# A hybrid decoder layer on eight cores: a denominator in PSUM bank 7, the merge stage's loads moved among the last head's transposes, and the first gate addition inside the normalisation

## The chip, the cores and the metric

The kernel runs on all 8 cores of one Trainium2 chip. Each core computes one of the 8 sequences of the batch with the same program, and no core waits for another. The metric is the device time of the slowest core in microseconds (us). Before the change three executions took 3749.03 us in the median (3746.41 to 3753.11). The profile comes from one more execution, on its slowest core, core 0.

The engines are PE (matrix products), DVE (vector), ACT (activations), POOL (GpSimd) and SP (here only a queue of transfers). PE writes its products into eight banks of PSUM, each 128 partitions by 512 float32, from which only ACT and DVE read. SP, ACT and POOL each issue transfers (DMA) in their own order.

## The reference

A token mixer and a SwiGLU, each between two RMS norms, added to the residual stream. S = 2048 tokens, D = 2048, eight stick-breaking (SB) heads and eight forgetting (FX) heads of 128, D_FF = 5632.

```python
u = rms_norm(x, norm_mix_pre)
q_sb, k_sb, v_sb, q_fx, k_fx, v_fx, f_logit, g_sb, g_fx = split(u @ w_in)
# stick-breaking: A[t,s] = sigmoid(z_ts) * prod_{s<j<t} (1 - sigmoid(z_tj)), s < t
# forgetting: softmax of z + cum[t] - cum[s], s <= t, cum = cumulative log forget gate
merged = sigmoid(g_sb) * (o_sb @ w_branch_sb) + sigmoid(g_fx) * (o_fx @ w_branch_fox)
h = x + rms_norm(merged @ w_out, norm_mix_post)
u2 = rms_norm(h, norm_ffn_pre)
out = h + rms_norm((silu(u2 @ w_gate) * (u2 @ w_up)) @ w_down, norm_ffn_post)
```

## The kernel before

Everything is kept transposed: channels on the partitions, tokens along the free dimension, in four chunks of 512 tokens. Weights come as float32 and are cast to bf16 on the way in by POOL's transfers. Every operation is recorded in program order into the list of its engine, with the waits that its tiles need (`op`, `group`, lines 131 to 141); the helper that issues them is line 84, so every row of the profile says L84 and tiles tell the operations apart. An engine works through its list in order.

**Prologue (lines 688 to 737).** A chunk `t` of x is loaded (`xs`), squared on ACT, summed over channels by PE into bank 7, and normalised on DVE: `norm_x(t, c)` for its 16 channel blocks `c` gives `uT`. The first head's k, q and v of a chunk are projected from `uT` (`proj_parts(0)`, three tiles of 16 products in four parts each); a tile takes the next bank of the list `pb` (line 392) and is read out by ACT. Then the first ten pairs of gate tiles are computed with seven half products each instead of eight (`gsteps`): products `p1` and `p2` need only raw weights (`graw`) and the two halves of `uT`; `p1` is copied to `gx` by ACT, DVE adds `p2` to it (`gadd`), ACT takes the sigmoid and stores it. `p6`, `p7` and `p5` need sums of weights (`gs`, `comb_run`) and differences of `uT` (`gT`, `tsum`), made on DVE. Before the change DVE's list is: 16 `norm_x` of chunk 1, eight `tsum`, the `gadd`, four of `comb_run`. PE's list is `p1`, `p2`, then the k, q and v tiles of chunk 1, then `p6`.

**Heads (lines 874 to 1131).** Sixteen heads run in turn, SB and FX alternating; each head's loop over key blocks is interleaved with the projection of the next head and with gate tiles as filler (`Filler`). Late parts are put on a list with a due time (`steps.after(us, f)`), and each piece of work advances that clock by an estimate (`steps.step`); so due times set places in the lists, not times on the chip.

- An SB head walks four chunks `c` in order, 24 pieces in all. A piece's scores `z` go to banks (2, 3) or (4, 5) in turn (`zpair`); a piece of up to 512 columns uses the first of the pair only. ACT makes `kap` and `bet` (two buffers each) from them, DVE scans `kap` into `Pr` and multiplies into `wp` (three buffers), and SP transposes `wp` into `WTA` or `WTB`. When a chunk is done, `pv` sums `WT` with V into bank 6 (due 12.0 later, line 949) and DVE reads it out (`Ost`).
- An FX head walks the chunks from 3 down to 0. Scores go to banks 2, 3 and 4, ACT makes `p`, PE sums `p` with V into bank 7 (odd chunks) or 6 (even). DVE sums `p` into `acc`; `finish_chunk` (line 1007) splits the sum into `acchi` and `acclo`, lets PE add them over the keys into the denominator's bank (`dbank`, line 961: bank 5 for all chunks), and DVE takes the reciprocal (`rec`) and multiplies. The part of chunk 0 falls due in the next SB head.
- In the last FX head the filler is two gates whose raw values are copied by DVE (`acc`) and stored by ACT (`graw`). Denominators come straight from PE (`p` with ones, `cbf`) in banks 4 and 5, and the merge stage is prepared: `free_wta` (due 20.0 after the last SB head's chunk 2, line 951) loads the SB outputs of chunks 0 and 1 (`OTsb`) over `WTA`; `sig_early` (due 1.0) loads the first gates (`sig`); `free_sb` (15.0) loads the other SB and the FX outputs; `wb_early` (15.0) is on POOL and loads the first merge weights (`wbr`).

**Merge and output projection (lines 1164 to 1349).** After the merge, `wout` runs the output projection in two halves of 16 blocks by two tiles. In its second half the filler `h0` (line 1281) finishes the first half: per item DVE scales `mixh`, POOL adds x (`xh`, 14 buffers), ACT squares into `sqb` (three buffers), SP stores `hs` and loads the next `xh`, and PE sums the square into bank 6 or 7 (`stat_mm`). That last step lags: an item's sum is issued only when more than two squares are pending (line 1291), and the rest at the end. The SwiGLU stages follow and are untouched.

Of the kernel before, what the change touches and what calls it, by code (L numbers as in the profile page):

```python
# [7 lines left out]
F32 = mybir.dt.float32  # L8
BF16 = mybir.dt.bfloat16
# [5 lines left out]
NH = 8  # L15
# [3 lines left out]
KC = D // 128  # L19
HK = KC // 2  # L20
FC = DFF // 128
NB = S // 128
NCH = S // 512
# [296 lines left out]
def _emit(nc, kb, banks, G, upto):  # L320
# [68 lines left out]
    VT = [Slot(kb, f"VT{i}", [128, 512], BF16, o_vt + 1024 * i) for i in range(2)]  # L389
    Ost = []  # L390
    cnt = {"p": 0, "o": 0, "vt": 0, "sg": 0}
    pb = [banks[6], banks[6]]

    def load_tile(n):
        if n >= 6 * NH:
# [69 lines left out]
    for g in range(2 * KC):  # L465
        c, kind = divmod(g, 2)
# [221 lines left out]
    p0 = proj_parts(0)  # L688
# [13 lines left out]
    POOL.wait(xs.rp[2].w)  # L702
    load_run(0)
    kb.dma(POOL, wfb.ds, wfb.t[:, :, :], wf_t, writes=[wfb.r])
    for c in range(KC):
        norm_x(1, c)
    for j in range(2):
        for op in range(4):
            tsum(0, j, op)
    first = gsteps(0)  # L710
    for it in first[0:2] + sum(p0[1], []):
        it()
    comb_run(0)
    load_run(1)

# [119 lines left out]
    steps = Steps()  # L835
# [41 lines left out]
    def attn_sb(hh, par, filler):  # L877
# [61 lines left out]
        for c in range(NCH):  # L939
            use = wt_place(hh, c)  # L940
            for r in range(4):
                n = 128 * (4 * c + r + 1)
                l1 = n if n <= 1024 else (n // 128 + 1) // 2 * 128
                piece(c, r, 0, S - n, l1, use)
                steps.step(l1 * SB_US / SBW)
                if l1 < n:
                    piece(c, r, 1, S - n + l1, n - l1, use)
                    steps.step((n - l1) * SB_US / SBW)
            steps.after(12.0, lambda c=c, use=use: pv(c, use))
            if hh == NH - 1 and c == NCH - 2:  # L950
                steps.after(20.0, free_wta)

    zfx = [banks[2], banks[3], banks[4]]
    bD, rD = banks[5]
    fc = {"z": 0}

    def attn_fox(hh, par, filler):
        qT, kT, V, vds = qkv[par]
        h = hh % NH
        final = hh == 2 * NH - 1  # L960
        dbank = [banks[4], banks[5]] if final else [banks[5], banks[5]]
        zbank = zfx[0:2] if final else zfx
        per_block = 1.3 if final else FX_US / FXW

        def block(c, b, n, ac, bO, rO, st):
            o = max(0, 128 * (b - 4 * c))
            zi = fc["z"]
            fc["z"] += 1
            bz, rz = zbank[zi % len(zbank)]
            p = pbuf[zi % 6]  # L970
            bD, rD = dbank[c % 2]
            kb.op(PE, "matmul", dict(out=bz[:, o:512], lhsT=kT.t[:, b * 128:(b + 1) * 128],
                                     rhs=qT.t[:, c * 512 + o:(c + 1) * 512], start=True, stop=True),
                  reads=[qT.rp[c], kT.rp[b // 4]], writes=[rz])
            kb.op(ACT, "activation", dict(out=p.t[:, o:512], in_=bz[:, o:512], func=AF.Exp,
                                          bias=biasT.t[:, c, h, b:b + 1]),
                  reads=[biasT.r], writes=[rz, p.r])
            if b >= 4 * c:
                kb.op(DVE, "tensor_tensor", dict(out=p.t[:, o:o + 128], in0=p.t[:, o:o + 128],
                                                 in1=mincl_bf, op=ALU.mult),  # L980
                      reads=[cbf.r], writes=[p.r])
            last = (b == n - 1)
            if final:
                pass
            elif b == 0:
                st["p0"] = p
                if c == 0:
                    kb.op(DVE, "tensor_copy", dict(out=ac.t[:, :], in_=p.t[:, :]), reads=[p.r], writes=[ac.r])
            elif b == 1 and c > 0:
                kb.op(DVE, "tensor_tensor", dict(out=ac.t[:, :], in0=st["p0"].t[:, :], in1=p.t[:, :], op=ALU.add),  # L990
                      reads=[st["p0"].r, p.r], writes=[ac.r])
            else:
                kb.op(DVE, "tensor_tensor", dict(out=ac.t[:, o:512], in0=ac.t[:, o:512], in1=p.t[:, o:512],
                                                 op=ALU.add), reads=[p.r], writes=[ac.r])
            filler.tick(1)

            def pvm():
                kb.op(PE, "matmul", dict(out=bO[:, o:512], lhsT=V.t[:, b, :], rhs=p.t[:, o:512],
                                         start=(b == 0), stop=last, skip_group_check=True),
                      reads=[V.rp[b // 4], p.r], writes=[rO])  # L1000
                if final:
                    kb.op(PE, "matmul", dict(out=bD[:, o:512], lhsT=ones_bf, rhs=p.t[:, o:512],
                                             start=(b == 0), stop=last, skip_group_check=True),
                          reads=[cbf.r, p.r], writes=[rD])
            steps.after(4.0, pvm)

        def finish_chunk(c, ac, bO, rO):
            bD, rD = dbank[c % 2]

            def split():  # L1010
                kb.op(ACT, "activation", dict(out=hi.t[:, :], in_=ac.t[:, :], func=AF.Copy), reads=[ac.r],
# [19 lines left out]
        for c in reversed(range(NCH)):  # L1031
# [3 lines left out]
            n = 4 * c + 4  # L1035
# [81 lines left out]
    for i in range(nH):  # L1117
        hh = heads[i]
        tiles = proj_tiles(i + 1) if i + 1 < nH else gates(99)
        if hh < NH:  # L1120
            filler = Filler(sum(interleave(tiles, gates(gsb[hh])), []), SBW)
            attn_sb(hh, i % 2, filler)
        else:
            if i + 1 == nH:
                steps.after(1.0, sig_early)
                steps.after(15.0, free_sb)
                steps.after(15.0, wb_early)
            filler = Filler(sum(tiles, []), FXW)
            attn_fox(hh, i % 2, filler)
        filler.flush()  # L1130
# [64 lines left out]
    sW = Seq(o_m, o_fx)  # L1195
    rstdm0 = Slot(kb, "rstdm0", [128, TH], F32, sW.take(4096), parts=2)
    rstd20 = Slot(kb, "rstd20", [128, TH], F32, sW.take(4096), parts=2)
    accm = [[Slot(kb, f"accm{hf}_{i}", [128, 512], F32, sW.take(2048)) for i in range(2)] for hf in range(2)]
    sqb = [Slot(kb, f"sqb{i}", [128, 512], BF16, sW.take(1024)) for i in range(3)]
    sqw = [Slot(kb, f"sqw{i}", [128, 512], F32, sW.take(2048)) for i in range(3)]  # L1200
    xh = [Slot(kb, f"xh{i}", [128, 512], F32, o_qkv + 2048 * i, dma=True) for i in range(12)]
    xh += [Slot(kb, f"xh{12 + i}", [128, 512], F32, sW.take(2048), dma=True) for i in range(2)]
    NX = len(xh)
    tmpw = Slot(kb, "tmpw", [128, 512], F32, o_bias)
    mst = [Slot(kb, f"mst{i}", [128, 512], F32, o, dma=True) for i, o in
# [68 lines left out]
    pend_h = []  # L1274
# [6 lines left out]
    def h0(n):  # L1281
        if n < 32:
            c, tc = order_h[n]
# [4 lines left out]
                  reads=[gains.r, rstdm0.rp[tc]], writes=[m.rp[tc]])  # L1288
            kb.op(POOL, "tensor_tensor", dict(out=m.t[:, hsl], in0=m.t[:, hsl], in1=xh[n % NX].t[:, :], op=ALU.add),
                  reads=[xh[n % NX].r], writes=[m.rp[tc]])  # L1290
        if len(pend_h) > 2 or n >= 32:
            while len(pend_h) > (0 if n >= 32 else 2):
                stat_mm(*pend_h.pop(0))
        if n > 0:
            n -= 1
            c, tc = order_h[n]
            m = mixh[c]
            hsl = slice(tc * 512, (tc + 1) * 512)
            q = sqb[n % 3]
            kb.op(ACT, "activation", dict(out=q.t[:, :], in_=m.t[:, hsl], func=AF.Square), reads=[m.rp[tc]], writes=[q.r])  # L1300
            pend_h.append((6 + tc, q.t[:, :], q.r, n < 2, n >= 30))
            kb.dma(SP, m.ds, hs[c * 128:(c + 1) * 128, hsl], m.t[:, hsl], reads=[m.rp[tc]], writes=[h_res[c][tc]])
            if tc == 1:
                h_res[c][0].w = h_res[c][1].w
            ld_x(n + NX)
# [486 lines left out]
```

How the kernel before makes its waits and increments, by code:

```python
    def replay(self, eng):  # L71
        regs = {}
        for it in self.prog:
            if it[0] == "w":
                eng.wait_ge(it[1], it[2])
            else:
                _, calls, sem, inc = it
                ins = None
                for meth, kw in calls:
                    if meth == "affine_select":
                        if kw["fill"] not in regs:
                            regs[kw["fill"]] = eng.to_reg(kw["fill"])
                        kw = dict(kw, fill=regs[kw["fill"]])
                    ins = getattr(eng, meth)(**kw)
                    if inc == 16:
                        ins.then_inc(sem, 16)
                if inc == 1:
                    ins.then_inc(sem, 1)
```

## Time and profile before

| | |
|---|---|
| median of three executions | 3749.03 us (3746.41 to 3753.11) |
| profiled execution | 3756.08 us |
| its span (core 0, the slowest) | 3754.5 us |
| spans of the other cores | 3722.3 to 3746.8 us |
| PE busy | 3530.6 us, 94% of the span |
| DVE busy | 1933.5 us, 51% |
| ACT busy | 1259.8 us, 34% |
| POOL busy | 513.6 us, 14% |
| chain that ended last | PE 81%, DVE 7%, DMA 4%, issue 3%, ACT 2%, SP's queue 2% |

PE is busy 94% of the span, and the chain of work that ended last runs through PE for 81% of it. What a change can bring is therefore in the few stretches in which PE waits, and in the slow ones behind them: the granted clock in the rows is a share of PE's full speed, and after a long wait PE runs at half for a while. Idle time of another engine costs nothing by itself. A row of the timeline gives the start, the length of the run of equal instructions, and in square brackets the idle time ahead of it with what ended it.

### The profile page before, as it was taken

Reading aid. Unit: us, or ns where it says so; the run is one execution under the profiler, and the core shown is the slowest. Engines: PE = TensorE matmul, PEld = TensorE weight load, DVE = VectorE, ACT = ScalarE, POOL = GpSimd, SP = SyncE. Lnnn points to the kernel's source line nnn. Section 1 sums busy time; section 2 is a strip of 40 time slices with the busy share of each in tenths; the row PEclk is TensorE's granted clock in tenths of the full one; section 3 lists DMA queues with packets and bytes.
Section 4 is the critical chain, followed back from the end, with each engine's and each line's share of the span. In section 5 each row is a group of like instructions: output and inputs, shape, how many; then the busy total and the mean of one; then the engine's idle time right before and its main releaser. Section 6 shows DMA issues by size and latency. Waiting matters only on the chain.

```text
span 3754.5 us, 51749 instructions; the slowest of 8 cores (3722.3 to 3754.5 us)
## 1 busy us (share of the span) xinstructions
PE 3530.6 (94%) x16285; PEld 1603.5 (43%) x16612; DVE 1933.5 (51%) x2579; ACT 1259.8 (34%) x1999; POOL 513.6 (14%) x747
## 2 busy tenths in 40 slices
PE   4899989999999997899989999999999999999996
PEld 1344434444444443344434444444444444444443
DVE  4343667877877875443186555552112555551022
ACT  2433556555656654101353222221112222221111
POOL 0000212211211211243050000000000000000011
PEclk7999999999999999999999999999999999999998
DMA  7536434444434528345786666668885667665463
GB/s 187 121 79 133 90 70 89 80 70 88 91 71 79 100 51 169 97 117 132 174 248 156 135 131 138 134 129 194 230 202 121 135 139 138 134 134 177 148 242 117
DMA packets 340460, 494.66 MB, mean 132 GB/s; under 512 B 197856, under 2 KB 229984, under 8 KB 329952
## 3 DMA queue, kind: packets, MB, share of 16 engines
q0 software_dynamic: 52368, 203.48, 30.1%
q1 hardware_dynamic: 260176, 253.23, 24.5%
q10 hardware_dynamic: 27648, 34.62, 2.9%
q8 instruction: 139, 2.28, 0.3%
q14 instruction: 129, 1.06, 0.1%
HBM read 521.67 MB, written 108.00 MB: 168 GB/s over the span
## 4 chain that ended last, share of the span: by engine, by line
PE 81%; DVE 7%; DMA 4%; issue 3%; ACT 2%; SPq 2%; POOL 0%; ACTq 0%; DVEq 0%; POOLq 0%
PE ps L84 81%; DVE rec L84 2%; SPq L84 2%; DVE Pr L84 2%; DMA xh<-xC 1%; DVE uT L84 1%; DVE wp L84 1%; DMA fB<-ffs 1%; DMA WTA<-wp 0%; DMA xs<-xC 0%; DVE fft L84 0%; ACT L84 0%; DMA fA<-xC 0%; DMA sigs<-sgst 0%; DMA WTB<-wp 0%
## 5 line engine op out<-in xcount | busy, mean ns | idle before, releaser
L84 PE MATMUL ps<-uT,wr 128*128 128x512 bf16 x3159 | 789.0, 386 | 44.8 <-DVE uT L84 19.7
L84 PEld LDWEIGHTS ps<-uT,wr 128*128 128x128 bf16 x3232 | 315.2, 99 | 410.4 <-issue 69.4
L84 PE MATMUL ps<-u,wsb 128*128 128x512 bf16 x1379 | 316.1, 379 | 7.3 <-DVE wsb L84 2.7
L84 PE MATMUL ps<-u,ws 128*128 128x512 bf16 x1379 | 316.4, 379 | 5.9 <-ACT vv L84 2.5
L84 ACT ACTIVATE p<-ps,biasT 128x512 bf16<-128x512 f32 (+1 forms) x320 | 196.9, 622 | 206.9 <-PE ps L84 181.1
L84 PE MATMUL ps<-u,raw 128*128 128x512 bf16 x1035 | 240.7, 379 | 1.1
L84 PE MATMUL ps<-u,rawb 128*128 128x512 bf16 x1036 | 240.7, 379 | 1.1
L84 PE MATMUL ps<-merged,wor 128*128 128x512 bf16 x1004 | 225.8, 383 | 5.2 <-POOL merged L84 2.6
L84 PE MATMUL ps<-aT,wdA 128*128 128x512 bf16 x992 | 220.8, 379 | 4.5 <-DVE aT L84 3.5
L84 DVE TENSOR_TENSOR_SCAN Pr<-kap 128x896 f32<-128x896 f32 (+7 forms) x128 | 208.2, 1626 | 8.7 <-POOL kap L84 4.9
L84 PEld LDWEIGHTS ps<-u,wsb 128*128 128x128 bf16 x1408 | 137.5, 98 | 172.4 <-issue 7.3
L84 PEld LDWEIGHTS ps<-u,ws 128*128 128x128 bf16 x1408 | 137.3, 98 | 172.2 <-issue 7.7
L84 ACT ACTIVATE kap<-ps 128x640 f32<-128x640 f32 (+4 forms) x192 | 148.9, 775 | 170.3 <-DVE Pr L84 82.4
L84 PE MATMUL ps<-aT,wdB 128*128 128x512 bf16 x906 | 201.7, 379 | 0.9
L84 DVE TENSOR_TENSOR wp<-bet,Pr 128x640 bf16<-128x640 f32 (+4 forms) x192 | 176.4, 919 | 38.2 <-DVE Pr L84 27.7
L84 PE MATMUL ps<-aT,wdC 128*128 128x512 bf16 x863 | 192.1, 379 | 0.9
L84 PE MATMUL ps<-uT,wgr 128*128 128x512 bf16 x754 | 181.8, 379 | 1.8 <-ACT VT L84 1.1
L84 DVE TENSOR_TENSOR acc<-acc,p 128x512 f32<-128x512 f32 (+3 forms) x231 | 137.4, 595 | 76.6 <-ACT p L84 59.8
L84 ACT ACTIVATE bet<-ps 128x640 f32<-128x640 f32 (+4 forms) x192 | 148.9, 775 | 46.9 <-DVE wp L84 17.1
L84 POOL TENSOR_SCALAR_AFFINE_SELECT kap<-kap 128x128 f32<-128x128 f32 x128 | 104.3, 815 | 434.0 <-ACT kap L84 433.7
L84 DVE TENSOR_TENSOR m<-ps,sig 128x512 f32<-128x512 f32 x128 | 88.5, 692 | 138.5 <-PE ps L84 138.5
L84 PEld LDWEIGHTS ps<-u,raw 128*128 128x128 bf16 x1056 | 103.3, 98 | 124.9 <-issue 0.6
(189 smaller groups left out, 4471.4 us busy)
## 6 DMA issues: line engine op xcount, KB each, us to landing
wr<-wqkv_t POOLq DMA_DIRECT2D x48, 512.0 KB, 7.1
raw<-wfg_t POOLq DMA_DIRECT2D x44, 512.0 KB, 6.5
raw<-wfu_t POOLq DMA_DIRECT2D x44, 512.0 KB, 8.5
rawb<-wfg_t POOLq DMA_DIRECT2D x44, 512.0 KB, 6.2
rawb<-wfu_t POOLq DMA_DIRECT2D x44, 512.0 KB, 8.3
xs<-xC SPq DMA_DIRECT2D x16, 1024.0 KB, 7.4
wdB<-wdb SPq DMA_DIRECT2D x11, 1408.0 KB, 6.0
sig<-sigs SPq DMA_DIRECT2D x30, 512.0 KB, 5.2
```

What stands on the lines that cost most here:

```text
L84: ins = getattr(eng, meth)(**kw)
```

## The change

Five edits. (1) In the prologue the k, q and v tiles take banks 6 and 5 in turn instead of bank 6 alone; the list is set back to bank 6 behind them. `norm_x` of chunk 1 is split after eight blocks, and `p1` and `p2` of the first gate with their `gadd` stand there. (2) The denominator of chunk 0 of every FX head but the last goes to bank 7. (3) Due times around the last head: the last `pv` 18.0 instead of 12.0, `free_wta` 14.0 instead of 20.0, `free_sb` 20.0, `wb_early` 21.0 and `sig_early` 30.0 instead of 15.0, 15.0 and 1.0. (4) `h0` lets four squares be pending instead of two, with five `sqb` buffers. (5) The room for these comes from `xh`, which has 13 buffers instead of 14.

```diff
--- before.py
+++ after.py
@@ -389,7 +389,7 @@
     VT = [Slot(kb, f"VT{i}", [128, 512], BF16, o_vt + 1024 * i) for i in range(2)]
     Ost = []
     cnt = {"p": 0, "o": 0, "vt": 0, "sg": 0}
-    pb = [banks[6], banks[6]]
+    pb = [banks[6], banks[5]]
 
     def load_tile(n):
         if n >= 6 * NH:
@@ -702,14 +702,19 @@
     POOL.wait(xs.rp[2].w)
     load_run(0)
     kb.dma(POOL, wfb.ds, wfb.t[:, :, :], wf_t, writes=[wfb.r])
-    for c in range(KC):
+    for c in range(HK):
+        norm_x(1, c)
+    first = gsteps(0)
+    for it in first[0:2]:
+        it()
+    for c in range(HK, KC):
         norm_x(1, c)
     for j in range(2):
         for op in range(4):
             tsum(0, j, op)
-    first = gsteps(0)
-    for it in first[0:2] + sum(p0[1], []):
+    for it in sum(p0[1], []):
         it()
+    pb[:] = [banks[6], banks[6]]
     comb_run(0)
     load_run(1)
 
@@ -946,9 +951,10 @@
                 if l1 < n:
                     piece(c, r, 1, S - n + l1, n - l1, use)
                     steps.step((n - l1) * SB_US / SBW)
-            steps.after(12.0, lambda c=c, use=use: pv(c, use))
+            tail = hh == NH - 1 and c == NCH - 1
+            steps.after(18.0 if tail else 12.0, lambda c=c, use=use: pv(c, use))
             if hh == NH - 1 and c == NCH - 2:
-                steps.after(20.0, free_wta)
+                steps.after(14.0, free_wta)
 
     zfx = [banks[2], banks[3], banks[4]]
     bD, rD = banks[5]
@@ -958,7 +964,7 @@
         qT, kT, V, vds = qkv[par]
         h = hh % NH
         final = hh == 2 * NH - 1
-        dbank = [banks[4], banks[5]] if final else [banks[5], banks[5]]
+        dbank = [banks[4], banks[5]] * 2 if final else [banks[7], banks[5], banks[5], banks[5]]
         zbank = zfx[0:2] if final else zfx
         per_block = 1.3 if final else FX_US / FXW
 
@@ -968,7 +974,7 @@
             fc["z"] += 1
             bz, rz = zbank[zi % len(zbank)]
             p = pbuf[zi % 6]
-            bD, rD = dbank[c % 2]
+            bD, rD = dbank[c]
             kb.op(PE, "matmul", dict(out=bz[:, o:512], lhsT=kT.t[:, b * 128:(b + 1) * 128],
                                      rhs=qT.t[:, c * 512 + o:(c + 1) * 512], start=True, stop=True),
                   reads=[qT.rp[c], kT.rp[b // 4]], writes=[rz])
@@ -1005,7 +1011,7 @@
             steps.after(4.0, pvm)
 
         def finish_chunk(c, ac, bO, rO):
-            bD, rD = dbank[c % 2]
+            bD, rD = dbank[c]
 
             def split():
                 kb.op(ACT, "activation", dict(out=hi.t[:, :], in_=ac.t[:, :], func=AF.Copy), reads=[ac.r],
@@ -1122,9 +1128,9 @@
             attn_sb(hh, i % 2, filler)
         else:
             if i + 1 == nH:
-                steps.after(1.0, sig_early)
-                steps.after(15.0, free_sb)
-                steps.after(15.0, wb_early)
+                steps.after(20.0, free_sb)
+                steps.after(21.0, wb_early)
+                steps.after(30.0, sig_early)
             filler = Filler(sum(tiles, []), FXW)
             attn_fox(hh, i % 2, filler)
         filler.flush()
@@ -1196,10 +1202,10 @@
     rstdm0 = Slot(kb, "rstdm0", [128, TH], F32, sW.take(4096), parts=2)
     rstd20 = Slot(kb, "rstd20", [128, TH], F32, sW.take(4096), parts=2)
     accm = [[Slot(kb, f"accm{hf}_{i}", [128, 512], F32, sW.take(2048)) for i in range(2)] for hf in range(2)]
-    sqb = [Slot(kb, f"sqb{i}", [128, 512], BF16, sW.take(1024)) for i in range(3)]
+    sqb = [Slot(kb, f"sqb{i}", [128, 512], BF16, sW.take(1024)) for i in range(5)]
     sqw = [Slot(kb, f"sqw{i}", [128, 512], F32, sW.take(2048)) for i in range(3)]
     xh = [Slot(kb, f"xh{i}", [128, 512], F32, o_qkv + 2048 * i, dma=True) for i in range(12)]
-    xh += [Slot(kb, f"xh{12 + i}", [128, 512], F32, sW.take(2048), dma=True) for i in range(2)]
+    xh += [Slot(kb, f"xh{12 + i}", [128, 512], F32, sW.take(2048), dma=True) for i in range(1)]
     NX = len(xh)
     tmpw = Slot(kb, "tmpw", [128, 512], F32, o_bias)
     mst = [Slot(kb, f"mst{i}", [128, 512], F32, o, dma=True) for i, o in
@@ -1288,15 +1294,15 @@
                   reads=[gains.r, rstdm0.rp[tc]], writes=[m.rp[tc]])
             kb.op(POOL, "tensor_tensor", dict(out=m.t[:, hsl], in0=m.t[:, hsl], in1=xh[n % NX].t[:, :], op=ALU.add),
                   reads=[xh[n % NX].r], writes=[m.rp[tc]])
-        if len(pend_h) > 2 or n >= 32:
-            while len(pend_h) > (0 if n >= 32 else 2):
+        if len(pend_h) > 4 or n >= 32:
+            while len(pend_h) > (0 if n >= 32 else 4):
                 stat_mm(*pend_h.pop(0))
         if n > 0:
             n -= 1
             c, tc = order_h[n]
             m = mixh[c]
             hsl = slice(tc * 512, (tc + 1) * 512)
-            q = sqb[n % 3]
+            q = sqb[n % 5]
             kb.op(ACT, "activation", dict(out=q.t[:, :], in_=m.t[:, hsl], func=AF.Square), reads=[m.rp[tc]], writes=[q.r])
             pend_h.append((6 + tc, q.t[:, :], q.r, n < 2, n >= 30))
             kb.dma(SP, m.ds, hs[c * 128:(c + 1) * 128, hsl], m.t[:, hsl], reads=[m.rp[tc]], writes=[h_res[c][tc]])
```

On DVE, in the prologue, the list before and after. `uT` is the normalised chunk, `gx` the first gate sum, `gT` are the differences of `tsum`, `gs` those of `comb_run`.

```order
 L84 TENSOR_SCALAR tmp_27_69<-ps 128x512
-L84 SCALAR_TENSOR_TENSOR uT_48<-xs_63,gains_45,rstd_26_68 128x512 x16
+L84 SCALAR_TENSOR_TENSOR uT_48<-xs_63,gains_45,rstd_26_68 128x512 x8
+L84 TENSOR_TENSOR gx_30_72<-ps,gx_30_72 128x512
+L84 SCALAR_TENSOR_TENSOR uT_48<-xs_63,gains_45,rstd_26_68 128x512 x8
 L84 TENSOR_TENSOR gT_42_84<-uT_48 128x2048
 L84 TENSOR_TENSOR gT_42_84<-uT_48,gT_42_84 128x2048 x2
```

The addition into `gx` leaves its place behind the eight `tsum` and stands between the two halves of the normalisation.

On PE, at the sixth piece of the SB head that follows an FX head (768 columns, in two products of 512 and 256). `e_dve_3` and `e_act_2` are the counters of DVE and ACT that a product waits for, `wr` is the next head's projection.

```order
 L84 MATMUL ps<-uT_48,wr_7_49 128x512 x12
 L84 MATMUL ps<-kT_16_58,qT_15_57 128x512 [waits e_act_2]
-L84 MATMUL ps<-kT_16_58,qT_15_57 128x256 [waits e_dve_3]
+L84 MATMUL ps<-kT_16_58,qT_15_57 128x256
 L84 MATMUL ps<-uT_48,wr_8_50 128x512 [waits d_wr1_11,e_act_2]
```

Its second product, in bank 5, loses the wait for DVE; the same stands at six more places.

On SP, in the last chunk of the last SB head (`WTB`, `wp`) and behind it. `OTs` is the store of a finished chunk, `V` the transposed values of the next head, `OTsb` the loads of `free_wta`.

```order
 L84 DMA_TRANSPOSE WTB_98<-wp_63_105 128x7x128
 L84 DMA OTs<-Ost_49_91 128x512
+L84 DMA OTsb_77_119<-OTs 128x8x512
+L84 DMA OTsb_78_120<-OTs 128x8x512
 L84 DMA_TRANSPOSE WTB_98<-wp_64_106 128x7x128
 L84 DMA_TRANSPOSE WTB_98<-wp_65_107 128x8x128
-L84 DMA OTsb_77_119<-OTs 128x8x512
-L84 DMA OTsb_78_120<-OTs 128x8x512
 L84 DMA_TRANSPOSE WTB_98<-wp_63_105 128x7x128
 L84 DMA_TRANSPOSE V_46_88<-VT_19_61 128x4x128
 L84 DMA_TRANSPOSE WTB_98<-wp_64_106 128x8x128
 L84 DMA_TRANSPOSE WTB_98<-wp_65_107 128x8x128
```

The two loads of `OTsb` move up by two transposes. The four loads of `sig`, which stood right behind the last row, now stand behind the loads of `free_sb` and the first store of the last head.

## Rows read from the trace of the kernel before

**Rows 1.** Spans by core: us from first to last instruction, mean granted clock.
```profile
core 0: 3754.5 us, clock 0.979
```

**Rows 2.** Waits of PE on core 0: us in total, times, longest us.
```profile
PE ps L84 <- DVE rec L84: 19.1, 7, 3.1
PE ps L84 <- DMA WTB<-wp: 17.4, 1, 17.4
...
PE ps L84 <- ACT sqb L84: 9.8, 7, 2.1
```

**Rows 3.** Timeline of PE in the prologue.
```profile
43.71 1.87 PE L84 MATMUL ps<-uT,wr 128*128 128x512 bf16 x4 [0.84 <-ACT kT L84]
...
57.20 3.62 PE L84 MATMUL ps<-uT,graw 128*128 128x512 bf16 x16
...
70.66 3.57 PE L84 MATMUL ps<-uT,wr 128*128 128x512 bf16 x8 [4.08 <-DVE uT L84]
84.23 6.05 PE L84 MATMUL ps<-uT,wr 128*128 128x512 bf16 x16 [10.01 <-ACT kT L84]
91.12 3.61 PE L84 MATMUL ps<-uT,wr 128*128 128x512 bf16 x16 [0.84 <-ACT qT L84]
94.57 5.34 PE L84 MATMUL ps<-gT,gs 128*128 128x512 bf16 x23
```

**Rows 4.** Timeline of ACT in the prologue.
```profile
83.49 0.60 ACT L84 ACTIVATE kT<-ps 128x512 bf16<-128x512 f32 x1 [0.52 <-ACT sgst L84]
```

**Rows 5.** Timeline of DVE in the prologue.
```profile
57.12 13.39 DVE L84 SCALAR_TENSOR_TENSOR uT<-xs,gains,rstd 128x512 bf16<-128x512 f32 x16 [1.55 <-ACT rstd L84]
...
80.29 0.68 DVE L84 TENSOR_TENSOR gx<-ps,gx 128x512 f32<-128x512 f32 x1
...
81.74 0.69 DVE L84 TENSOR_TENSOR gs<-gs,graw 128x1024 bf16<-128x1024 bf16 x1 [0.17 <-DVE gs L84]
```

**Rows 6.** Timeline of PE at the start of two SB heads.
```profile
697.29 0.37 PE L84 MATMUL ps<-kT,qT 128*128 128x256 bf16 x1 [2.69 <-DVE rec L84]
697.52 4.05 PE L84 MATMUL ps<-uT,wr 128*128 128x512 bf16 x12
...
715.61 0.43 PE L84 MATMUL ps<-kT,qT 128*128 128x512 bf16 x2
...
988.48 0.43 PE L84 MATMUL ps<-kT,qT 128*128 128x512 bf16 x2
```

**Rows 7.** Timeline of ACT in the same two heads.
```profile
713.53 0.60 ACT L84 ACTIVATE bet<-ps 128x512 f32<-128x512 f32 x1 [0.68 <-DVE wp L84]
...
987.73 0.60 ACT L84 ACTIVATE bet<-ps 128x512 f32<-128x512 f32 x1 [0.80 <-DVE wp L84]
```

**Rows 8.** Timeline of PE around the last SB head's last pv, core 0.
```profile
1459.82 0.38 PE L84 MATMUL ps<-qT,kT 128*128 128x512 bf16 x1
1477.61 5.36 PE L84 MATMUL ps<-WTB,V 128*128 128x512 bf16 x16 [17.41 <-DMA WTB<-wp]
```

**Rows 9.** Timeline of PE at the same pv on core 4.
```profile
1474.78 5.91 PE L84 MATMUL ps<-WTB,V 128*128 128x512 bf16 x16 [9.42 <-DMA WTB<-wp]
```

**Rows 10.** Timeline of SP's issues in the same stretch, core 0.
```profile
1442.36 1.20 SPq L84 DMA_DIRECT2D OTsb<-OTs  x2
1444.16 5.64 SPq L84 DMA_TRANSPOSE WTB<-wp  x1
...
1452.16 19.57 SPq L84 DMA_TRANSPOSE WTB<-wp  x2
```

**Rows 11.** Chain that ended last, in order of time: start, us, what.
```profile
1452.16 15.80 SPq L84
```

**Rows 12.** Timeline of ACT in the same stretch, core 0.
```profile
1469.81 0.69 ACT L84 ACTIVATE p<-ps,biasT 128x512 bf16<-128x512 f32 x1 [10.28 <-DMA graw<-acc]
```

**Rows 13.** Window of h0: us, PE PEld DVE ACT POOL busy (instructions), clock, DMA share, GB/s.
```profile
1884.00:1943.00 59.00, 51.21 (x228) 22.17 (x230) 58.20 (x42) 32.47 (x58) 50.53 (x36) 1.00 1.01 275
```

**Rows 14.** Instructions of POOL in h0: busy us, mean ns, idle before by releaser.
```profile
L84 POOL TENSOR_TENSOR mixh<-mixh,xh 128x512 f32<-128x512 f32 x32 | 50.0, 1580 | 17.9 <-DVE mixh L84 13.6 <-DMA xh<-xC 3.0 <-DVE accm L84 1.3
```

## The prediction, written before the changed kernel was run

> **What bounds the kernel now.** I read the spans of the cores first: core 0 is the slowest and its trace is the one used [rows 1]. Then the page's chain of waits, which PE fills for the most part, and the waits of PE in total: behind two causes that the change does not touch stand the reciprocals `rec`, the transposes `WTB<-wp` and the squares `sqb` [rows 2], each beside an edit. The reader should see that these are few and local; a wait that goes brings its own length only if nothing else is late right behind it. So each place is then read in the timeline of PE and of the engine that it waits for. After long waits PE is slow for a while: 16 products took 6.05 us behind the 10.01 us wait, and 3.61 us in the next tile [rows 3].
>
> **Edit 1, the prologue.** Before: PE ends the k tile of chunk 1 at 70.66 + 3.57 = 74.23 and waits 10.01 us for its read-out `kT` [rows 3]. ACT does that at 83.49, behind the sigmoid of `gx` [rows 4], and `gx` is added by DVE only at 80.29, behind the normalisation and eight differences [rows 5]. The q and v tiles follow, and the products with `gs` begin at 94.57 [rows 3].
>
> After: eight of 16 normalisations end at 57.12 + 6.7 = 63.8 [rows 5]. The added product has been complete since 57.20 + 3.62 = 60.8 [rows 3], so DVE does not wait there; the addition costs 0.68 [rows 5], and the second half, and with it the end of the k tile, comes 0.6 later, at about 74.8. The q tile needs no read-out of k, as it is in the other bank. Its length lies between 3.61 and 6.05; PE has run since 71.3 by then, so I take 4.5. With v at 3.61 PE reaches the `gs` products at 82.9. These need the second combination, at 81.74 + 0.69 = 82.4 on DVE, which does the same work up to there as before [rows 5]. Gain 94.57 - 82.9 = 11.7. Ahead of it, chunk 0's q tile loses a wait of 0.84 [rows 3]; the sums and the normalisation behind it come up to that much sooner, and I count 0.8. Sum 12.5. Bounds: 9.3 if q takes 6.05, v waits its 0.84 and the start brings nothing; 13.5 if q takes 3.61 and the start brings 1.0. What is late next is DVE's combination, half a microsecond ahead of PE. The chunk 2 loads that `norm_x` issues come 0.6 later for two of four; their squares are a whole gate pair away, which hides it.
>
> **Edit 2, the denominator in bank 7.** In seven SB heads the second product of the sixth piece waits for `rec` of the FX head before it, 19.1 us in all [rows 2]; one such wait is 2.69, and the 12 products behind it take 4.05 where 12 x 3.61 / 16 = 2.7 would do [rows 6, 3]. So 2.69 to 4.0 us each seem to be for the taking. But DVE runs that reciprocal in the same place as before, and the scans of the pieces queue behind it. PE can run ahead only as far as the score banks come free, which is when ACT has made `bet` of two pieces earlier, and `bet` waits for DVE's `wp`. The tightest place is the twelfth piece: `bet` ends at 713.53 + 0.60 = 714.13 and PE issues the product at 715.61, so it can move by 1.48 [rows 6, 7]. In the other head shown it is 988.48 - (987.73 + 0.60) = 0.15. Of the seven, four read like the first and three like the second (0.15 to 0.4). Sum 4 x 1.48 + 1.0 = 6.9 us. Bounds: 0, if DVE takes up all of it, and 7 x 4.0 = 28, if DVE gains as well. I take 6.9, since it rests on the nearest rows. Bank 7 itself is free in time: the read-out of chunk 1 that used it comes before the reciprocal in DVE's list.
>
> **Edit 3, the last head.** On core 0 the last `pv` waits 17.41 us for transposes and then takes 5.36 at a low clock [rows 8]; on core 4 it waits 9.42 and takes 5.91 [rows 9]. The loads `OTsb` are issued at 1442.36, and the transposes behind them slow down: 5.64, then 19.57 for two, where a start-to-end of 15.80 for the first alone is on the chain [rows 10, 11]. After: `pv` stands 6.0 us of estimated work later, so that FX blocks fill that time; the loads go about 6 us earlier (14.0 instead of 20.0), into a quieter stretch; the `sig` loads leave the stretch in which the last transposes land. Against it: the blocks need ACT, and ACT was held 10.28 us by a store of `graw`, until 1469.8 [rows 12]. So part of the six turns into a wait for `p`. On core 4 I take 8 us, nearest to the whole wait: 9.42 plus 2.3 of clock (5.91 - 3.6) less 3.7 for ACT. Bounds 3 (half of the six) and 11.7. On core 0 I take 13, within 6 and 19.4 by the same counting. `sig` lands later but is first used after the last head; the 20 us and more of blocks between its new place and the merge hide it, and if they did not, DVE's first merge product would wait.
>
> The Trainium skill ("DMA: Bandwidth & Descriptors", section "Queues, rings and completion order") says that each DMA engine takes turns between the queues that have work, packet by packet, and works off one queue in its order. The slow transpose right behind the loads agrees with the second half, 5.64 us [rows 10]. By the first half POOL's loads, which do not move, keep their turns, and the late transposes stay as slow as they are; the sum of this edit would then be at its lower end, which is the first rival.
>
> **Edits 4 and 5, the squares.** PE waits 9.8 us for `sqb` [rows 2]. But in that stretch DVE is busy 58.20 of 59.00 us and POOL 50.53 [rows 13]; their chain sets the pace, and all squares must be summed before PE goes on. More of them pending moves PE's waits to the end and removes none: 0. With 13 `xh` buffers each load is issued one item later, (50.0 + 17.9) / 32 = 2.1 us, and POOL already waits 3.0 us for them [rows 14]: a loss of 1, between -2 (a gain, if waits of PE held ACT back) and +3 (the loss of 2 in full, and PE slow behind one longer wait).
>
> **Sum.** Against the profiled execution, 3756.08 us (a span of 3754.5 [rows 1]): 12.5 + 6.9 + 13 - 1 = 31.4, so 3724.7. The median shown is 3749.03, 7.05 below, about what core 0's `pv` waited more than core 4's (17.41 - 9.42 = 8.0). So for the median I use core 4's price: 3749.03 - (12.5 + 6.9 + 8 - 1) = 3722.6, say 3723.
>
> **The rivals.**
> 1. *Only pv's place helps.* POOL's loads hold the late transposes where they are. For: the two slowest stand well behind the loads, when those should be over [rows 10]. Against: core 4 shows half the wait with the same order. Edit 3 brings 3: 3728.
> 2. *New waits take the place.* DVE eats all of edit 2, ACT's `graw` stores most of edit 3, and the squares cost 2. For: the tight heads with 0.15 [rows 6, 7] and ACT's 10.28 [rows 12]. 12.5 + 0 + 3 - 2 = 13.5: 3735.5.
> 3. *DVE gains as well.* Then 12.5 + 28 + 11.7 = 52: 3697. Against it stands DVE's full list from the reciprocal to the twelfth piece, without a gap to close.
> 4. *Slower: the moved loads choke the transposes.* Five transposes instead of three stand behind `OTsb`. If each took the worst 15.80 [rows 11], the last would be issued at 1436.4 + 79.0 = 1515.4 instead of 1452.16 + 19.57 = 1471.7 [rows 10], and `wp` buffers would hold DVE. Less the 6.0 that `pv` moves, a loss of 38: 3749.03 - 12.5 - 6.9 + 1 + 38 = 3768.6. It decides from the point where `pv` waits 34 us on core 4 (9.42 + 6.0 + the 18.4 of the other edits). Against: the first behind the loads took 5.64, not 15.80.
> 5. *An edit does not do what it says.* For edit 4 this is in the sum already: 0.
>
> **How the numbers follow.** Forecast 0.52 (own range 3713 to 3733), rivals 1 to 4 with 0.15, 0.12, 0.08 and 0.05, and 0.08 for what I do not see, half of it within the 0.2% (7.5 us) that a measurement of this kernel can tell from no change, half faster. So faster 0.91, same 0.04, slower 0.05. The range of 3706 to 3738 takes in the forecast and rivals 1 and 2, leaves out most of 3, all of 4 and part of the rest.
>
> **What would show it.** Edit 1: PE's 10.01 wait for `kT` gone, `gs` products at about 82 to 83. Edit 2: no wait of PE for `rec`; new short waits for `bet`, the distance from one FX head's end to the next shorter by 0 to 1.5, not by 4. Edit 3: `pv` on core 0 without or with a short wait, a wait of PE for ACT's `p` ahead of it. Edits 4 and 5: PE's waits for `sqb` together again near 10 us, as one long one. It is wrong if `pv` still waits over 10 us, if the heads shorten by more than 2 us each, or if DVE stands still in the first normalisation.

## The result, and the profile after

The changed kernel takes 3726.65 us, the kernel before 3751.07 us (medians of four executions each): a ratio of 0.9938, 95% interval 0.9916 to 0.9961, so faster by 0.6%. The prediction was 3723, from 3706 to 3738. Some executions lay in a disturbed state with one die at a lower clock; ratios, and all numbers below, leave them out (the medians without them are 3726.0 and 3749.03).

The first view is again that of the spans of the cores. Of before, core 1 beside the slowest [rows 1]; then three cores of after.

```profile
core 1: 3722.3 us, clock 0.987
```

```profile
core 0: 3718.4 us, clock 0.987
core 1: 3721.2 us, clock 0.988
...
core 3: 3725.6 us, clock 0.988
```

In these profiled executions core 0 gained 36.1 us and core 1 only 1.1. The metric is the slowest core, so two things must be kept apart: what a core gains in the mean, and by how much the slowest stands above that mean. For the first I put the timelines of all eight cores side by side, at the same instructions in both profiled executions. Mean of eight cores, us:

| stretch | before | after | change | predicted |
|---|---|---|---|---|
| start to the first `gs` product | 94.7 | 81.5 | -13.2 | -12.5 (edit 1) |
| to the first FX head's last reciprocal | 457.0 | 458.3 | +1.3 | 0 |
| to the seventh's, six pairs of heads | 824.7 | 819.6 | -5.1 | -6.9 in seven (edit 2) |
| to the first merge product | 134.7 | 128.0 | -6.7 | -8 to -13 (edit 3) |
| merge, to the first product of `wout` | 236.0 | 235.2 | -0.8 | 0 |
| `wout` with `h0`, to the last sum of `accm` | 248.4 | 256.6 | +8.2 | +1 (edits 4, 5) |
| the rest | 1740.2 | 1740.7 | +0.5 | 0 |
| span | 3735.7 | 3719.9 | -15.8 | |

Edits 1 and 2 came about as forecast, edit 3 somewhat below its price, and edits 4 and 5 did not. The lines that answer to the rows of before, all of core 0.

PE's waits (us in total, times, longest), as [rows 2]:

```profile
PE ps L84 <- ACT bet L84: 13.4, 24, 1.3
...
PE ps L84 <- ACT sqb L84: 10.0, 5, 2.7
PE ps L84 <- DMA OTfx<-OTs: 8.1, 1, 8.1
...
PE ps L84 <- DMA wor<-wob: 5.8, 2, 5.6
```

The waits for `rec` and for `WTB` are gone. Waits for `bet` stand in place of the first (3.4 before). The squares are as before in total, and the wait for `wor`, here 5.8, was 1.6.

PE's timeline in the prologue, as [rows 3], ACT's, as [rows 4], and DVE's, as [rows 5]:

```profile
70.60 11.40 PE L84 MATMUL ps<-uT,wr 128*128 128x512 bf16 x40 [3.68 <-DVE uT L84]
81.93 5.34 PE L84 MATMUL ps<-gT,gs 128*128 128x512 bf16 x23
```

```profile
74.27 0.60 ACT L84 ACTIVATE kT<-ps 128x512 bf16<-128x512 f32 x1 [8.46 <-PE ps L84]
78.65 0.60 ACT L84 ACTIVATE qT<-ps 128x512 bf16<-128x512 f32 x1 [3.78 <-PE ps L84]
```

```profile
56.46 6.75 DVE L84 SCALAR_TENSOR_TENSOR uT<-xs,gains,rstd 128x512 bf16<-128x512 f32 x8 [1.54 <-ACT rstd L84]
63.12 0.68 DVE L84 TENSOR_TENSOR gx<-ps,gx 128x512 f32<-128x512 f32 x1
63.72 6.73 DVE L84 SCALAR_TENSOR_TENSOR uT<-xs,gains,rstd 128x512 bf16<-128x512 f32 x8
...
81.09 0.69 DVE L84 TENSOR_TENSOR gs<-gs,graw 128x1024 bf16<-128x1024 bf16 x1 [0.17 <-DVE gs L84]
```

The end of the k tile, q and v run as one block of 40 products without a gap; DVE does not stop for `gx`.

SP's issues at the end of the last SB head, as [rows 10], and the last `pv`, as [rows 8]:

```profile
1411.23 1.20 SPq L84 DMA_DIRECT2D OTsb<-OTs  x2
1412.76 9.09 SPq L84 DMA_TRANSPOSE WTB<-wp  x3
...
1423.47 9.01 SPq L84 DMA_TRANSPOSE WTB<-wp  x2
```

```profile
1441.93 3.30 PE L84 MATMUL ps<-WTB,V 128*128 128x512 bf16 x16
```

The last two transposes take 9.01 us, not 19.57, and `pv` comes 9 us behind them, at full speed (granted clock 1.00). Core 0 of before was the extreme: in the mean of the cores the two go from 13.6 to 9.9.

POOL's loads of `wbr`, before and after:

```profile
1448.28 1.07 POOL L84 DMA_DIRECT2D wbr<-wb_t  x2
```

```profile
1424.00 1.07 POOL L84 DMA_DIRECT2D wbr<-wb_t  x2
```

Though edit 3 gives them a later due time, they still go out within 4 us of the start of the last two transposes (1452.16 and 1423.47).

The window of `h0`, as [rows 13], and what POOL's additions waited for, as [rows 14] (us, times):

```profile
1842.20:1913.30 71.10, 55.03 (x232) 23.50 (x236) 55.26 (x43) 35.68 (x63) 51.40 (x39) 0.90 1.01 266
```

```profile
  DMA xh<-xC: 13.8, 7
  DVE mixh L84: 12.7, 9
```

The same window of before, over the whole of `h0`:

```profile
1884.00:1948.40 64.40, 52.60 (x232) 22.64 (x235) 59.07 (x43) 35.30 (x63) 53.55 (x39) 0.98 1.01 285
```

`h0` takes 71.1 us instead of 64.4, and POOL waits 13.8 us for `xh` instead of 3.0. The transfers fill their 16 engines (share 1.01) in both, but move 266 GB/s instead of 285.

### The profile page after: what moved, and what is told of

It reads as the page before. It is cut to its first block, busy times and chain, and to the rows that moved or that the text cites. A ratio compares the mean times of both kernels' runs of the same rounds, so it can differ in the third digit from the quotient of the medians.

```text
span 3725.6 us, 52065 instructions; the slowest of 8 cores (3715.8 to 3725.6 us)
## 1 busy us (share of the span) xinstructions
PE 3542.7 (95%) x16612; PEld 1599.7 (43%) x16612; DVE 1927.9 (52%) x2579; ACT 1258.0 (34%) x1999; POOL 511.9 (14%) x747
## 4 chain that ended last, share of the span: by engine, by line
PE 80%; DVE 8%; DMA 4%; issue 3%; ACT 3%; SPq 2%; POOL 0%; ACTq 0%; DVEq 0%; POOLq 0%
PE ps L84 80%; DVE Pr L84 2%; DVE rec L84 2%; SPq L84 2%; DVE wp L84 1%; DMA fA<-xC 1%; DVE uT L84 1%; DMA graw<-acc 1%; DMA xs<-xC 0%; ACT kap L84 0%; DMA sigs<-sgst 0%; DMA WTA<-wp 0%; DVE fft L84 0%; ACT L84 0%; DMA xh<-xC 0%
## 5 line engine op out<-in xcount | busy, mean ns | idle before, releaser
L84 PEld LDWEIGHTS ps<-merged,wor 128*128 128x128 bf16 x1024 | 100.9, 99 | 132.9 <-issue 15.5
```

The lines of the kernel that those rows point to most:

```text
L84: ins = getattr(eng, meth)(**kw)
```

## The experiments

Each was timed beside the kernel before on the same chip: e1 to e4 on one, e5 to e8 on a second, e9 and e10 on a third. "Mean" is the mean span of the eight cores over all timed executions, which scatters by about 2 us, in a single execution by up to 5; the slowest core scatters more. Before: 3736.3, 3736.9 and 3737.8 in the mean on the three, 3751.5 to 3754.6 in the median of the slowest core, so differences between the groups are less sure than those inside one. After: 3718.2 and 3726.0. Stretches are read from one profiled execution each.

### Which of edits 4 and 5 costs

**e1: two pending squares, three `sqb`, 14 `xh`.** The cut leaves out the limit of two pending squares and `n % 3` in `h0`, which are set back as well.

```diff
-    sqb = [... for i in range(5)]
-    xh += [... for i in range(1)]
+    sqb = [... for i in range(3)]
+    xh += [... for i in range(2)]
```

> The changed kernel (3726.65 us) with edits 4 and 5 undone: two pending squares, three sqb, 14 xh. Theory A (the prediction): these two edits cost 1, so about 3725.7. Theory B (from the trace after the change, in which the output projection with h0 takes 256.6 us instead of 248.4 as the mean of eight cores): they cost 8.2, so about 3718.4, and the stage is back at 248 us.

**e2: 13 `xh`, with the squares of before.** 

> The changed kernel with edit 4 alone undone: two pending squares and three sqb, still 13 xh. Theory B1: the buffer of xh taken away is what costs, because POOL waits for xh (13.8 us against 3.0) while the stretch's transfers are at their limit; then this stays near 3726.5 with the stage at about 256 us. Theory B2: the squares cost it, because PE no longer waits for sqb one at a time, runs ahead and meets loads of wor that are not there (5.8 us); then this is near 3718.5. Theory A: 3726 to 3727 in any case, with the stage at 249 to 250.

**e3: 14 `xh`, with the squares of after.** The cut shows where the five `sqb` go; `xh` has its second further buffer again.

```diff
     merged[0].kill()
+    sqb = [Slot(kb, f"sqb{i}", [128, 512], BF16, o_u + 32768 + 1024 * i) for i in range(5)]
```

> The changed kernel with edit 5 alone undone: 14 xh, still four pending squares and five sqb (these in the room that the first half of merged leaves free). Theory B1 (the xh buffer costs): about 3718.5, the stage at 248 us, POOL's wait for xh back near 3 us. Theory B2 (the squares cost): 3724 to 3727, the wait for wor stays at 3 to 7 us. Theory A: 3725.7.

**e4: e1 with eight more `xh`.** The cut is against e1.

```diff
     merged[0].kill()
+    xh += [Slot(kb, f"xh{14 + i}", [128, 512], F32, o_u + 32768 + 2048 * i, dma=True) for i in range(8)]
+    NX = len(xh)
+    for n in range(14, NX):
+        ld_x(n)
```

> As the kernel with edits 4 and 5 undone, and eight further xh buffers in the room that the first half of merged leaves free, whose loads are issued as soon as the first half of the output projection ends. Theory B1: POOL's wait for xh goes to 0, and DVE's list alone sets the pace of h0: 0 to 3 us less than the kernel with edits 4 and 5 undone, so 3715 to 3718.5. Rival: the eight loads of 256 KB come ahead of the loads of wor, PE waits for wor, and 2 to 5 us are lost: 3720 to 3723.

| | `xh` | squares | slowest core | mean | `wout` with `h0` | POOL waits for `xh` (mean of cores) |
|---|---|---|---|---|---|---|
| before | 14 | 2 | 3754.1 | 3736.3 | 248.4 | 1.2 |
| after | 13 | 4 | 3726.0 | 3718.2 | 256.6 | 10.7 |
| e1 | 14 | 2 | 3724.5 | 3712.8 | 251.1 | 4.9 |
| e2 | 13 | 2 | 3726.9 | 3718.4 | 255.8 | 9.0 |
| e3 | 14 | 4 | 3721.8 | 3714.0 | 253.2 | 7.0 |
| e4 | 22 | 2 | 3719.9 | 3710.2 | 248.2 | 0 |

Theory B1 holds: with 13 buffers the stage takes 256, whatever the squares; giving the buffer back is worth 4.2 to 5.6 in the mean (after against e3, e2 against e1), going back to two squares -0.2 to 1.2. The stage grows with POOL's wait for `xh`, by 0.6 to 0.9 us for each us of wait over e4. With 22 buffers that wait is gone, and DVE alone holds POOL, as the groups of POOL on core 0 of e4 show (idle before, by releaser):

```profile
L84 POOL TENSOR_TENSOR mixh<-mixh,xh 128x512 f32<-128x512 f32 x32 | 51.5, 1629 | 14.7 <-DVE mixh L84 14.7
```

The slowest core alone would have misled: by it e1 (3724.5) lies nearer to the prediction's 3725.7 than to 3718.4. And e1 is not back at 248, though its code in this stage is that of before. Nor is e3, with 253.2 and a wait of 7.0 where B1 said 248 and 3. That is taken up in e9. e4 lies above its forecast of 3715 to 3718.5, which started from an e1 at 3718.4; from the measured e1 it is 2.6 less in the mean, within the 0 to 3 expected, and its rival does not show (PE's waits for `wor` are 0.7 to 2.9).

### The last head

Both on e4. **e5: the last `pv` due 12.0.**

```diff
-            steps.after(18.0 if tail else 12.0, lambda c=c, use=use: pv(c, use))
+            steps.after(12.0 if tail else 12.0, lambda c=c, use=use: pv(c, use))
```

> The kernel with eight xh more (fastest 3714.5 us; last FX head from the reciprocal of the head before it to the merge 127.6 us in the mean of the cores), with the last pv due 12.0 again; the moved loads stay. Theory A (rival 1 of the prediction: only the place of pv helps): the wait for WTB<-wp comes back at 3 to 10 us and the stretch takes 131 to 134. Theory B (the loads in front of two more transposes are what helps: after the change the last transposes are issued by 1441.7 and pv comes at 1450.2 on core 3): pv 6 us earlier waits 0 to 2 us, and the stretch stays at 127 to 129.

**e6: `free_wta` 20.0 and `sig_early` 1.0.**

> The same kernel with free_wta due 20.0 and sig_early 1.0 as before the change; the last pv stays at 18.0 (free_sb and wb_early must then stay behind it, at 20.0 and 21.0). Theory A (pv's place): no or short waits for WTB<-wp, the stretch at 127 to 129. Theory B (the loads): the last transposes are as late as before on every second core, the wait of 9 to 17 us there comes back less the 6 us that pv stands later, 3 to 11 us on four cores and nothing on the others; the stretch takes 129 to 133 in the mean, and the slowest core 3 to 10 us more.

The stretch to the merge takes 127.6 in e4, 130.4 in e5, 130.4 in e6, and 134.7 before. So either half alone brings 4.3 and both 7.1: neither theory is right alone. Over the whole kernel e5 and e6 lie 2.4 and 1.6 above e4 in the mean (3712.6, 3711.8; slowest core 3721.4, 3722.1), hardly more than the scatter, so the reading rests on the stretch. In e5 the wait for `WTB` is 1.5 to 3.9 on all cores. PE's `pv` on its core 7:

```profile
1434.39 5.82 PE L84 MATMUL ps<-WTB,V 128*128 128x512 bf16 x16 [3.93 <-DMA WTB<-wp]
```

In e6 that wait is 0 to 2.7, and the last two transposes take 13.3 in the mean, as before. The loss sits on two cores (stretches of 138.5 and 133.9; the other six take 127.2 to 129.4). On core 2, where those transposes take 20.01 us, it appears one step on: ACT waits for a store of `graw`, and PE for ACT's `p`. Timelines of ACT and PE on core 2:

```profile
1450.44 1.27 ACT L84 ACTIVATE p<-ps,biasT 128x512 bf16<-128x512 f32 x2 [10.62 <-DMA graw<-acc]
```

```profile
1451.28 0.59 PE L84 MATMUL ps<-qT,kT 128*128 128x512 bf16 x1 [8.84 <-ACT p L84]
```

That is the 10.28 of [rows 12] again. The transfer share is 1.12 there from 1431 to 1451, so I read it thus: a later `pv` only passes full transfers on to the next who needs them; loads that are out of the way relieve them. e6 sets `free_wta` and `sig_early` back together; the `sig` loads stand behind the transposes in SP's list, so those of `OTsb` are the likelier part, but no run parts the two.

### What limits edit 2

**e7: e4 with a copy for the reciprocal of chunk 0** in the seven heads (their chunk 0 is left undivided).

```diff
+                if c == 0 and not final:
+                    kb.op(DVE, "tensor_copy", dict(out=rec.t[:, :], in_=bD[:, :]), ...)
+                else:
```

(Cut; the reciprocal stands in the `else`.)

> The kernel with eight xh more, in which the seven FX heads but the last copy the denominator of chunk 0 (0.69 us) instead of taking its reciprocal (3.35 us); so chunk 0 of these heads is not divided rightly. Theory A (the prediction: DVE's list from the reciprocal to the twelfth piece limits what edit 2 brings, and PE feels it as waits for bet): 2.7 us less on DVE at the start of each SB head, the waits for bet fall from 13 to below 8 us, and a pair of heads takes 135.0 to 135.8 instead of 136.1. Theory B (PE's own work sets 136.1): the pair stays at 136.1, the waits for bet only move. Theory C (DVE limits the whole SB head): 133.4.

The mean falls by 10.4 to 3699.8, in only two executions (3704.4 and 3695.1). Six pairs of heads take 809.6 instead of 819.9, 1.7 less for each pair, where DVE has 2.66 less to do, and PE waits less for `bet` (e4's core 0: 13.0 in 23):

```profile
PE ps L84 <- ACT bet L84: 5.3, 13, 0.8
```

In the mean of the cores five of the six pairs take 134.3 to 135.0, a little below theory A's range and above 133.4 (the fourth takes 136.6, against 139.1 in e4): DVE's list limits it first, and PE close behind. Theory B is out.

### Two waits that are left

**e8: e4 with the last values loaded as soon as they are stored.** The cut leaves out that only `get_last(0)` remains behind the last head.

```diff
+                if final and c < 3:
+                    get_last(c + 1)
                 store_O(hh, c, ost)
```

> The kernel with eight xh more, in which the loads of the last FX head's values (chunk t of OTfx) stand in SP's list ahead of the store of the next chunk, instead of behind all stores. Theory: the wait of 9.3 us of the second group of products of the merge is SP's list order only (the load of chunk 3 stands behind the store of chunk 0, which waits for DVE's last reciprocal). It goes, with the half clock behind it (3.57 instead of 1.89): 9 to 12 us less, 3703 to 3710. Rival: PE then waits at the group of chunk 0 for its load, 3 groups of 1.7 us later, and only 3 to 6 us are won.

3709.6, mean 3700.8: 9.4 less. On core 0 PE goes from the first group of the merge to the second without a wait for `OTfx`. The second group in the changed kernel, then both in e8:

```profile
1496.63 3.17 PE L84 MATMUL ps<-OTfx,wbr 128*128 128x512 bf16 x8 [8.13 <-DMA OTfx<-OTs]
```

```profile
1487.16 0.63 PE L84 MATMUL ps<-OTsb,wbr 128*128 128x512 bf16 x1 [0.22 <-issue]
1487.59 2.92 PE L84 MATMUL ps<-OTfx,wbr 128*128 128x512 bf16 x8
```

The rival's wait at chunk 0 is 0 to 1.5 us. **e10: e8 with the four chunks of a gate apart.** The cut leaves out the readers and the other stores: `sig_res` covers all gates, so those of the earlier stages are parted too.

```diff
-    sig_res = [Res(f"sig{g}") for g in range(2 * KC)]
+    sig_res = [[Res(f"sig{g}_{t}") for t in range(NCH)] for g in range(2 * KC)]
-                           writes=[sig_res[g]])
+                           writes=[sig_res[g][tc]])
```

> The kernel with the last values early (3709.6), in which each of the four chunks of a gate has its own dependence, so that a store of graw on ACT no longer waits for the landing of the store before it. Theory: ACT's waits of 3 to 8 us for graw in the last FX head go, PE's waits for p (5 to 8 us) fall to below 4, the last head gets 2 to 5 us shorter, 3705 to 3708. Rival: the acc buffers (two, copied by DVE) bind the stores in the same way, and nothing changes: 3709 to 3711.

3706.9, mean 3697.6: 3.2 less, and a ratio of 0.9882 (0.9857 to 0.9907) to the kernel before, against 0.9889 (0.9857 to 0.9921) of e8; the slowest core alone does not tell the two apart. In the last head ACT no longer waits for `graw` (3.9 to 10.9 in the changed kernel), PE's waits for `p` (5.2 to 8.1 in e8) fall to 1.5 to 2.9, and the stretch to the merge takes 122.2 on every core instead of 127.9. But 3.6 to 4.8 come back for `OTfx`, since the head now ends sooner than that load, and the merge takes 230.6 instead of 225.3: of the 5.6 only 0.3 are left. The profiled execution gains more in the stretch before the first FX head's last reciprocal (456.0, against 458.9 in e8 and 457.0 or more in the other runs), where ACT waited 3.4 us per core for stores of `sigs` in e8 and none in e10. The 3.2 may come from these parted stores; no run shows it by itself.

### Edits 1 and 2 alone

> The kernel before with edits 1 and 2 alone. The stage means of the eight cores add up: 13.2 (prologue) and 5.1 (heads) less, so 3718 in the mean of the cores against 3736.5 before; the last head takes 134.7 in the mean with the wait for WTB<-wp at 9 to 17 us on every second core, so the slowest core is at 3732 to 3738. For the output projection with h0, whose code is that of before: theory L (cores in step press on the same memory): with the cores 20 to 30 us apart as before it takes 248 to 249 us and POOL waits 1 to 2 us for xh, where the kernel with squares and xh back took 251.1 and waited 4.9; theory M (spread of single runs): it is anywhere from 248 to 252, without regard to how far the cores are apart.

3733.3 in the median of the slowest core, mean 3720.8: 17.0 less, where the two stretches in the table add up to 18.3. The last head takes 134.6 with waits for `WTB` of 3.0 to 15.0, so the slowest core stands 12.5 above the mean, where that of before stands 16.8 in the same series.

The output projection, with the code of before, takes 247 to 261 us in this one execution. The products of `wout` on cores 0, 1, 4 and 5 (ns of one, least/median/most, then first and last start in us):

```profile
L84 PE MATMUL ps<-merged,wor x1004: 376/379/634, 1736.6 to 1989.2; 128*128 128x512 bf16 x168
```

```profile
L84 PE MATMUL ps<-merged,wor x1024: 377/379/634, 1736.5 to 1989.2; 128*128 128x512 bf16 x171
```

```profile
L84 PE MATMUL ps<-merged,wor x1024: 376/379/634, 1735.6 to 1978.4; 128*128 128x512 bf16 x171
```

```profile
L84 PE MATMUL ps<-merged,wor x1024: 376/379/631, 1718.5 to 1961.3; 128*128 128x512 bf16 x171
```

Cores 0 and 1 begin within 0.1 us of each other and take 252.6 and 252.7 from the first product to the last; 4 and 5 are 17 us apart and take 242.8. The window of `h0` on core 0, then on core 4:

```profile
1859.90:1928.70 68.80, 54.63 (x221) 23.16 (x227) 51.28 (x41) 33.65 (x59) 50.27 (x38) 0.91 1.03 259
```

```profile
1858.90:1918.50 59.60, 50.36 (x225) 21.71 (x226) 57.48 (x41) 32.78 (x58) 52.62 (x38) 1.00 1.03 307
```

The same list of transfers, with the engines full in both, moves 259 GB/s on the one and 307 on the other. Over the runs with this code the stage goes with how far apart the two cores of a pair (0 and 1, 2 and 3, ...) begin it:

| pair's distance, us | stage of the two cores, us | from |
|---|---|---|
| 14 to 32 (four pairs) | 247.1 to 251.1 | before |
| 17 and 27 | 247.1 to 249.0 | e9 |
| 14 | 247.4, 248.2 | e1 |
| 6 to 8 (three pairs) | 248.2 to 255.8 | e1 |
| 4.5 | 249.1, 257.6 | e9 |
| 0.1 | 260.6, 261.2 | e9 |

That speaks for theory L, within a pair, and against M. It is not the number of cores that begin together: in e9 cores 3 and 4 begin within 2 us of core 0 and take 249.1 and 247.1. In e4, where nothing waits for `xh`, the stage takes 247 to 250 though the cores of each pair are 3 to 7 us apart. The Trainium skill ("DMA: Bandwidth & Descriptors", section "Bandwidth") says that two cores of one memory domain that both stream get about half of its rate each. The table agrees in direction, with 259 GB/s in step and 307 apart. No run sets the distance by itself, so the cause is supported, not isolated.

## Why the prediction was right, and where it was wrong

**Edit 1: right, in mechanism and size.** 94.57 - 81.93 = 12.64 on core 0 against 12.5. The parts hold as well: the granted clock was 0.50 until 75.0, so the q tile, from ACT's read-out of k to that of q, took 4.4 where I took 4.5, and the start came 0.66 sooner, not 0.8. DVE's second combination ends at 81.78, just ahead of PE: it is the next bound, as said.

**Edit 2: right in mechanism, somewhat short in size.** PE no longer waits for `rec`, and waits for `bet` instead. On core 0 the six pairs shorten by 2.0, 1.6, 0.3, -0.1, 2.0 and 1.4, which is about the forecast's mix of 1.48 and 0.15 to 0.4; in the mean 5.1 for six, since cores like core 1 had fewer of the slow kind and the fourth pair got 0.6 longer. Rival 3 fell with it, and e7 shows DVE as the limit.

**Edit 3: about right in size, half right in reason.** 15.9 on core 0 (13 forecast), 10.0 on core 4 (8 forecast), 6.7 in the mean, since four cores had little to wait for. (Core 0's upper bound adds up to 19.2 and not 19.4; the 3.7 for ACT on core 4 was a choice without a row.) Both halves of the edit help, by e5 and e6. The wait for `p` that I expected ahead of `pv` did not come; on core 0 it stands behind it, 3.9 at two places, with ACT's waits for `graw`, and by e10 the head alone is 5.6 shorter without them, which the merge behind it takes back. Rival 1 rested on a rule of the Trainium skill ("DMA: Bandwidth & Descriptors", "Queues, rings and completion order"), that each engine takes turns between queues, so that late transposes stay slow beside POOL's loads. The trace does not bear that out as the limit here: POOL's loads still go out beside the last two transposes, and these went from 19.57 to 9.01 (mean of the cores 13.6 to 9.9). In e6, with SP's loads back, they take 13.3. The order within SP's own queue decided.

**Edits 4 and 5: wrong.** The failed step is "a loss of 1, between -2 and +3"; by e1 it is 5.4, and 8.2 in the stage. Edit 4 is 0 as forecast (-0.2 to 1.2), though PE's waits for `sqb` stayed five short ones of at most 2.7 and did not become one long one. For edit 5 I counted one shift of 2.1 us against POOL's 3.0 and took DVE's and POOL's chain as the pace [rows 13]. The transfer share of 1.01 stands in that same row. With the transfers at their limit a load that is issued later is not made up: an `xh` that comes late delays the item behind which the load 13 items on is issued (this feedback is read from the order, not tested by itself). The rest of the 8.2, 2.7 (251.1 less 248.4), lies in no line of edits 4 and 5: e1 pays it too. The pairs' table suggests why: the edits took away delays of single cores and so brought the cores of a pair into step in the stage whose transfers are full. This is not shown by itself, and not edit 3's alone, since in e9 two pairs are in step without it.

**The sum: right by two errors that cancel.** Forecast 26.4 less in the median, measured 23.0 (3749.03 to 3726.0; 28.1 against the longer series of before in e1 to e4, 3754.1). In the mean the cores gained only 18.1 (from 3736.3 in that series to 3718.2). The rest of the 28.1 is that the slowest stands 7.8 above the mean where it stood 17.8. I had seen core 0's wait as exceptional, and priced edit 3 by core 4 for that; but the median of slowest cores is made of such exceptions, and fewer of them paid 10 that the sum did not hold, about as much as the underrated loss (7.2 in the stage) and the shortfalls of edits 2 and 3 (1.8 and 1.3) took. By e9 some 4 of the 10 came with edits 1 and 2 already. So the number was met partly by luck.

## What to carry to other kernels

Where the transfer share of a window is 1, read that first: buffers and prefetch depth can then be time, and "one item later" is no small price. The share alone does not tell it: e4 has 1.0 in `h0` too and waits for nothing. Compare all cores at the same instruction before pricing a change to the slowest: mean gain and spread are two terms, and a wait that only some cores have counts fully in the slowest. A wait on a transfer is often made by what stands ahead of it in the same queue (e8: 9.4 us for an order of eight instructions on SP; that wait was 9.9 in the list of before, ahead of the squares, and the prediction passed over it).

## What was not expected of the hardware

Two neighbouring cores in step seem to slow each other where transfers are full: 259 against 307 GB/s at the same busy share. So an even program may lose by being evened out. And the waits of the last head come in pairs as well: in the profile of before cores 0, 2, 4 and 6 waited 8.6 to 17.4 us for `WTB`, cores 1, 3, 5 and 7 only 3.0 to 4.1; in e9 core 1 waited 10.6 and core 0 only 4.7. Which core of a pair is late is not settled here.
